# Feed-forward layers: gate and up as seven products per chunk with X stationary, down products as a second phase

**Profiler page.** One profiled execution on the slowest core, in us unless ns is written; L12 is line 12 of the kernel. 1 busy time (PEld: TensorE's weight loads), 2 busy tenths in 40 slices (PEclk: granted clock), 3 DMA queues, 4 the chain that ended last, 5 costly groups with the idle time before them and its releaser, 6 DMA issues.

```text
span 2655.0 us, 41351 instructions
## 1 busy us (share of the span) xinstructions
PE 2600.8 (98%) x17475; PEld 1679.7 (63%) x17475; DVE 905.3 (34%) x2071; ACT 456.3 (17%) x913; POOL 11.0 (0%) x23
## 2 busy tenths in 40 slices
PE   8999999999999999999999999999999999999998
PEld 6777877777778877787788888633333343334333
DVE  2223632232226432234467665422222212221223
ACT  0001410010004300034442224211111101111111
POOL 0000000000000000000000000000000000000000
PEclk9999999999999999999999999999999999999999
DMA  8545244453445334453310103799999999999997
GB/s 269 197 159 206 80 182 179 146 206 143 161 171 190 143 143 158 174 221 126 104 44 4 50 4 115 307 414 420 420 420 417 420 420 412 420 419 419 406 420 297
DMA packets 92058, 637.46 MB, mean 240 GB/s; under 512 B 10680, under 2 KB 10680, under 8 KB 18576
## 3 DMA queue, kind: packets, MB, share of 16 engines
q1 hardware_dynamic: 90288, 629.67, 59.7%
q0 software_dynamic: 1600, 5.38, 0.9%
HBM read 632.38 MB, written 2.62 MB: 239 GB/s over the span
## 4 chain that ended last, share of the span: by engine, by line
PE 95%; DVE 2%; ACT 1%; DMA 1%; issue 1%; DVEq 0%; SPq 0%
PE ps L1367 27%; PE ps L667 23%; PE ps L686 10%; PE ps L901 6%; PE ps L792 4%; PE ps L1325 3%; PE ps L852 2%; PE ps L1305 2%; PE ps L1150 1%; PE ps L1161 1%; PE ps L1166 1%; PE ps L1356 1%; PE ps L948 1%; PE ps L1265 1%; DMA ring<-weights 1%; PE ps L761 1%
## 5 line engine op out<-in xcount | busy, mean ns | idle before, releaser
L667 PE MATMUL ps<-X,ring 128*128 128x256 f32 x2816 | 626.4, 381 | 9.7 <-DMA ring<-weights 6.8
L667 PEld LDWEIGHTS ps<-X,ring 128*128 128x128 f32 x2816 | 537.0, 191 | 117.4 <-issue 44.3
L1367 PE MATMUL ps<-ring,arena 128*64 128x512 f32 (+1 forms) x1248 | 338.4, 593 | 1.0 <-ACT arena L1849 0.7
L1367 PE MATMUL ps<-arena 128*64 128x512 f32 (+1 forms) x1224 | 336.9, 593 | 1.0 <-ACT arena L1849 0.7
L1932 DVE TENSOR_TENSOR arena<-ps,arena 128x256 f32<-128x256 f32 x88 | 37.3, 424 | 624.3 <-ACT arena L1469 624.1
L1367 PEld LDWEIGHTS ps<-ring,arena 128*64 128x64 f32 (+1 forms) x1248 | 111.6, 141 | 179.3 <-issue 171.2
L1367 PEld LDWEIGHTS ps<-arena 128*64 128x64 f32 (+1 forms) x1224 | 111.2, 142 | 174.4 <-issue 168.0
L901 PE MATMUL ps<-arena,ring 128*128 128x256 f32 x784 | 173.0, 380 | 0.0
L1469 ACT ACTIVATE arena<-ps 128x256 f32<-128x256 f32 x88 | 33.6, 383 | 802.1 <-PE ps L667 802.1
L686 PE MATMUL ps<-arena 128*128 128x512 f32 x352 | 165.5, 591 | 0.0
L2590 DVE TENSOR_SCALAR X<-ps 128x256 f32<-128x256 f32 (+1 forms) x64 | 28.8, 449 | 396.2 <-PE ps L1367 396.2
(11 more groups left out here) (520 smaller groups left out, 2771.2 us busy)
## 6 DMA issues: line engine op xcount, KB each, us to landing
ring<-weights SPq DMA_DIRECT2D x366, 1024.0 KB, 7.9
arena<-weights SPq DMA_DIRECT2D x153, 1024.0 KB, 19.8
con<-weights SPq DMA_DIRECT2D x25, 1024.0 KB, 20.8
vec<-weights SPq DMA_DIRECT2D x25, 1024.0 KB, 20.6
vec<-weights SPq DMA_DIRECT2D x25, 512.0 KB, 14.9
con<-weights SPq DMA_DIRECT2D x25, 512.0 KB, 17.7
con<-consts SPq DMA_DIRECT2D x1, 1872.5 KB, 13.8
vec<-vectors SPq DMA_DIRECT2D x1, 1671.5 KB, 16.6
```

Of the source, the lines that this page charges most:

```text
L667: last = mm(dst[:, which, :], w[:, k, f * P:(f + 1) * P], X[:, k, :], start=(k == 0), stop=(k == KD - 1))
L1367: last = mm(put(half), stationary(4 * kq + k), part[:, at:at + 512], start=False, stop=(kq == 1 and k == 3))
```

**Starting point.**

| what | before |
|---|---|
| time, median of 3 runs | 2657.34 us (2656.93 to 2658.84) |
| profiled execution, span | 2655.0 us |
| TensorE matmul busy (PE) | 2600.8 us, 98% of the span |
| VectorE busy (DVE) | 905.3 us, 34% |
| ScalarE busy (ACT) | 456.3 us, 17% |
| share of TensorE in the chain that ended last | 95% |
| of the chain: gate and up matmuls (L667) / down matmuls (L686) | 23% / 10% |
| read from HBM | 632.38 MB, 239 GB/s over the span |

**Reference program.**

```python
def _swiglu(x, wg, wu, wd):
    return (jax.nn.silu(x @ wg) * (x @ wu)) @ wd

for l in range(DEPTH):                      # DEPTH = 2
    h = 0.5 * _swiglu(x, ffn_w_gate[l, 0], ffn_w_up[l, 0], ffn_w_down[l, 0])
    x = _layernorm(ALPHA * x + h, ln_g[l, 0], ln_b[l, 0])
    ...                                     # mixer, layernorm
    h = 0.5 * _swiglu(x, ffn_w_gate[l, 1], ffn_w_up[l, 1], ffn_w_down[l, 1])
    x = _layernorm(ALPHA * x + h, ln_g[l, 2], ln_b[l, 2])
```

**Modification.** Chunk 0 of each network stays a direct product, but with X stationary and the weights moving. The chunks 1 to 10 form gate and up together as one product of X (256 tokens by 1024) with 1024 by 512 weights, again by seven half-size products: each is 4 matmuls with X, or a sum of blocks of X, stationary and 256 weight columns moving. VectorE makes the sums of X once per network, and four sums of weights of 128x1024 per chunk, and joins the seven products in PSUM to the four quarters of the result. The result now has tokens on the partitions, so the gated values are turned by TensorE (four transposes per chunk), copied by ScalarE and kept for all chunks on chip. The down products come as a second phase behind the last chunk, the residual's matmuls moved between the phases. The order of the weight blocks in the ring follows, and the loads of ring slots 2 and 3 are issued ahead of the two tables of constants at the start. The loops on the engines are written out.

```diff
+        TSUM = [area(FIRST_T if n < 3 else LAST_T, 2, 4, D)[0] for n in range(2 * LAYERS)]
+        WSUM = [area((FIRST_T if n < 3 else LAST_T) + 4 * D, 2, 4, 512)[0] for n in range(2 * LAYERS)]
+        CTOK = [area(12288 if n < 3 else 24724, 2, 2, 2, P)[0] for n in range(2 * LAYERS)]
...
+        def ffn_order():
+            gates = [max(3 * j - 1, 0) for j in range(FCH)]
+            return [b for g in gates for b in (g, g + 1)] + [g + 2 for g in gates[1:]] + [FFN_BLOCKS - 1]
...
-                add(("ffn", 2 * l), range(first, first + FFN_BLOCKS))
+                add(("ffn", 2 * l), [first + b for b in ffn_order()])
...
+        G_BANK = [{1: 5, 2: a, 4: 0, 5: 1, 6: 2, 3: 3, 7: 13 - a} for a in ADA_SIDE]
...
+            for s in range(2, 4):
+                sp.dma_start(ring[:, s, :], weights[STORED[s], :, :]).then_inc(slot_loaded[s], 16)
             sp.dma_start(con[:, :], consts).then_inc(con_loaded, 16)
             sp.dma_start(vec[:, :], vectors).then_inc(vec_loaded, 16)
-            for s in range(2, RING):
-                sp.dma_start(ring[:, s, :], weights[s, :, :]).then_inc(slot_loaded[s], 16)
+            for s in range(4, RING):
+                sp.dma_start(ring[:, s, :], weights[STORED[s], :, :]).then_inc(slot_loaded[s], 16)
...
+                def first_chunk():
+                    for h in range(2):
+                        for which in range(2):
+                            w = W(base + which, KD)
+                            if h == 0 and (which or n):
+                                loaded(base + which)
+                            for k in range(KD):
+                                if which == 0:
+                                    columns_in(h, k)
+                                    if n == 0 and h == 0 and k % 4 == 0:
+                                        pe.wait_ge((first_half, slot_loaded[0])[k // 4], 16)
+                                last = mm(ps[:, (5, bank[7])[h], which * T:(which + 1) * T], X[:, k, h * P:(h + 1) * P], w[:, k, :],
+                                          start=(k == 0), stop=(k == KD - 1))
+                            if h:
+                                last.then_inc(block_used, 1)
+                        if h == 0:
+                            last.then_inc(prod_done, 1)
...
+                def product(q, left, right):
+                    for k in range(4):
+                        last = mm(ps[:, bank[q], 0:T], left[:, k, :], right[:, :, k, :], start=(k == 0), stop=(k == 3))
+                    if q == 3:
+                        last.then_inc(block_used, 2)
+                    elif q in (1, 2, 6, 7):
+                        last.then_inc(prod_done, 1)
...
+                def turn_hidden(j, h):
+                    pe.wait_ge(hid_ready, token_half(n, j, h))
+                    if j or h:
+                        pe.wait_ge(ht_ready, token_half(n, j, h) - 1)
+                    if j == 1 and h == 0 and n == 0:
+                        pe.wait_ge(dve_step, DVE_STEP["rv_ready"])
+                    for l in range(2):
+                        last = nc.tensor.transpose(ps[:, 4, l * T + h * P:l * T + (h + 1) * P], HTK[h][:, l, :], ident)
+                    last.then_inc(ht_done, 1)
...
+                def chunk(j):
+                    b = base + 2 * j
+                    w, _ = gate_up(b)
+                    ts = TSUM[n][:, j % 2, :, :].rearrange("p q (w k e) -> p q w k e", w=2, k=4)
+                    if j == 1:
+                        pe.wait_ge(hid_ready, token_half(n, 0, 0))
+                    else:
+                        pe.wait_ge(m_kept, kept(n, j - 1))
+                    loaded(b)
+                    loaded(b + 1)
+                    product(1, X[:, 0:4, 0:P], w[:, :, 0:4, 0:P])
+                    if j == 1:
+                        pe.wait_ge(con_loaded, 16)
+                        if n == 3:
+                            pe.wait_ge(act_step, ACT_STEP["ctx_std"])
+                    turn_hidden(j - 1, 0)
+                    if j == 1 and n:
+                        pe.wait_ge(ada_kept, m)
+                    if j > 1:
+                        pe.wait_ge(c_ready, summed_c(n, j - 1, 0))
+                    product(2, X[:, 4:8, 0:P], w[:, :, 4:8, 0:P])
+                    pe.wait_ge(t_ready, sums_made(n, j))
+                    if j > 1:
+                        pe.wait_ge(c_ready, summed_c(n, j - 1, 1))
+                    product(4, X[:, 4:8, P:2 * P], ts[:, 3, :, :, :])
+                    turn_hidden(j - 1, 1)
+                    if j == 1:
+                        pe.wait_ge(t_ready, sums_made(n, 0))
+                    product(5, S1, ts[:, 0, :, :, :])
+                    if j == 1 and n == 0:
+                        pe.wait_ge(vec_loaded, 16)
+                        pe.wait_ge(ht_ready, 2)
+                        mm(ps[0:HEADS, 4, 0:P], V("rel_bias", 0, HEADS)[0:32, :], C("bucket")[0:32, :],
+                           start=True, stop=True).then_inc(pe_step, 1)
+                    product(6, S2, ts[:, 1, :, :, :])
+                    product(3, S4, w[:, :, 4:8, P:2 * P])
+                    if j == 1:
+                        pe.wait_ge(hid_ready, token_half(n, 0, 1))
+                    product(7, S3X, ts[:, 2, :, :, :])
...
+                def down(c):
+                    slot = base + 2 * FCH + c
+                    hs = HS[:, c % 2, :].rearrange("p (q t) -> p q t", q=4)
+                    h = [HTT[:, c, f, t * P:(t + 1) * P] for t in range(2) for f in range(2)]
+                    w = W(slot, 4)
+                    t = [WSUM[n][:, c % 2, i, :] for i in range(4)]
+                    loaded(slot)
+                    pe.wait_ge(ht_ready, token_half(n, c, 1))
+                    for which, left, right in ((1, h[0], w[:, 0, :]), (2, h[1], w[:, 2, :]), (6, hs[:, 1, :], t[2]), (5, hs[:, 0, :], t[0]),
+                                               (3, hs[:, 3, :], w[:, 3, :]), (7, hs[:, 2, :], t[1]), (4, h[3], t[3])):
                         if which == 6:
-                            pe.wait_ge(sums_ready, S)
-                        last = mm(ps[:, M_BANK[which], :], left, right, start=begins and which in (1, 5, 6), stop=False, skip_group_check=True)
...
+                first_chunk()
...
+                for j in range(1, FCH):
+                    chunk(j)
+                for which, cols in ((7, X[:, 4:8, P:2 * P]), (4, XR), (2, X[:, 0:4, 0:P]), (3, X[:, 4:8, 0:P])):
+                    if which in (7, 2):
+                        pe.wait_ge(c_ready, summed_c(n, FCH - 1, which == 2))
                     for k in range(4):
...
+                turn_hidden(FCH - 1, 0)
+                down(0)
+                turn_hidden(FCH - 1, 1)
+                for c in range(1, FCH):
+                    down(c)
...
-                        act.wait_ge(block_used, used)
-                    if not (isinstance(J, int) and J == 0):
-                        act.wait_ge(hidden_ready, J * 2 + f)
-                    A(SG[:, f, 0, :], ps[:, 5 if early else 4, 0:T], ACT.Silu).then_inc(silu_ready, 1)
...
+                        act.wait_ge(c_ready, summed_c(n, j, h))
+                        gate = CTOK[n][:, h, :, gate_up(base + 2 * j)[1], :]
+                    A(SIL[h], gate, ACT.Silu).then_inc(silu_ready, 1)
+                def turned(j, h):
+                    act.wait_ge(ht_done, token_half(n, j, h))
+                    A(HTT[:, j, :, h * P:(h + 1) * P], ps[:, 4, :].rearrange("p (l t) -> p l t", l=2)[:, :, h * P:(h + 1) * P], ACT.Copy).then_inc(ht_ready, 1)
+                def kept_product(j):
+                    act.wait_ge(prod_done, made(n, j, 1))
+                    A(P1T, ps[:, G_BANK[n][1], 0:T], ACT.Copy).then_inc(m_kept, 1)
...
+                for j in range(1, FCH):
+                    if j > 1:
+                        silu(j - 1, 1)
+                    kept_product(j)
+                    turned(j - 1, 0)
+                    turned(j - 1, 1)
+                    if j == 1 and n == 0:
+                        first_constants()
+                    silu(j, 0)
+                silu(FCH - 1, 1)
+                turned(FCH - 1, 0)
+                turned(FCH - 1, 1)
+                for which, count, copy in ((1, 1, P1K), (7, 6, P7K)):
...
+                def sums13(j, between=None):
+                    b11, b21, b12, b22, t = quarters(j)
+                    for b in (base + 2 * j, base + 2 * j + 1):
+                        dve.wait_ge(slot_loaded[b % RING], 16 * (b // RING + 1))
+                    at = mark(v.tensor_tensor(t[0], b12, b11, ALU.subtract))
+                    if between is not None:
+                        between()
+                    v.tensor_tensor(t[2], b22, b12, ALU.subtract)
+                    return at
+                def sums24(j, at):
+                    b11, b21, b12, b22, t = quarters(j)
+                    dve.wait_ge(dve_chain, at)
+                    at = mark(v.tensor_tensor(t[1], b22, t[0], ALU.subtract))
```

(237 more changed lines are left out.)

114 lines of the change are left out of this document (45 added, 69 removed).

**Predicted.** The prediction took TensorE's instruction stream to bound the feed-forward layers. Removing 69 us of matmuls and adding 24 us of transposes left 45 us less; with 2 us taken off that gain for the start, it gave 2614 us, range 2603 to 2634.

**Effect.** Run time went down by 1.3%.

| what | before | after |
|---|---|---|
| time, median | 2657.84 us (2656.93 to 2658.84, 4 runs) | 2621.29 us (2620.33 to 2623.77, 4 runs) |
| ratio to before | | 0.9866, 95% interval 0.9855 to 0.9878 |
| profiled execution: its time, its span | span 2655.0 us | 2620.62 us, span 2618.8 us |
| TensorE busy | 2600.8 us, 98% | 2551.7 us, 97% |
| VectorE busy | 905.3 us, 34% | 1203.6 us, 46% |

The kernel is 36.5 us faster. VectorE has 298 us more work, and TensorE still sets the time. The chain of waits of the kernel after shows a steady chunk of the second network and the start of the next (columns: start us, us, what). L726 are the seven products, L739 the transposes.

The account below looks back on a forecast made before the run.

Parts of the forecast that it names:

- 69 us of matmuls go: Gate and up on TensorE: ten chunks in each of four networks lose 320 instructions at 0.216 us, 69 us removed.
- 176 transposes cost 24 us: Added TensorE work: 176 transposes of 128 columns at 0.135 us each, 24 us.
- The 0.135 us: Predicted cost per added transpose on TensorE, taken from existing ones as 10.8 / 80.
- VectorE keeps pace in the steady chunks: Steady chunks: VectorE's new work, roughly 9 us against TensorE's 12.6 us per chunk, should not stall TensorE.
- The warning that its 1024-wide sums could take twice as long: Strongest way to a slower kernel: VectorE needs some 14 us per chunk, ending near 2674 us; chance of slower 0.05.
- 2 us taken off the gain for the start: Start: VectorE waits for later weight blocks before gating chunk 0's second half, and small operations share its queue; 2 us lost.

**Why the prediction was right, and where its sum was off.**

The change made the kernel faster because it took matmul time off TensorE, which sets the time: seven products in place of eight in 40 chunks, 320 instructions. With one product of eight instructions put back in each chunk, the kernel took 2688.71 us, 67.4 us more than the changed kernel's 2621.29 us. The gain would have been about 50 us and came to 36.5 us because in the first network TensorE lost some 15 us more than before, waiting for VectorE and running at half clock behind these waits. The prediction said 2614 us, 2603 to 2634; its mechanism was right, and two terms of its sum were mis-sized, in opposite directions.

- *69 us of matmuls go.* Right. 0.216 us per instruction was read off a steady stretch of the kernel before, and the product put back cost 1.73 us per chunk, 0.216 us per instruction, in a steady chunk.
- *176 transposes cost 24 us.* Too much. They take 0.22 us a pair in the chain, 0.11 us each, 19 us in all. The 0.135 us came from dividing a group's busy time by its count. Busy time runs to the end of the last instruction of each short burst, 278 ns behind its start, while in a stream the next instruction starts after 0.11 us. For the new group the same division gives 34.0 / 176 = 0.19 us, and its chain 0.11 us, as they stand between matmuls. The Trainium skill, page "TensorE: Matmul & The Clock Gate", section "Part 4: PE-mode transpose", gives about 275 ns for a 128x128 bf16 transpose in one kernel's context, and says that access latency dominates it. This trace agrees on the duration of one, here of 32-bit data (275 ns in the mean), and shows that it is not what a further one costs.
- *VectorE keeps pace in the steady chunks.* Right. From 340 to 1100 us, where the second to fourth network lie, TensorE waited 0.4 us. VectorE had new sums of 1.22 us and joins of 0.42 us, and in 38 of the 40 chunks it was itself waiting for a product of TensorE ahead of one of its joins. The warning that its 1024-wide sums could take twice as long did not come true.
- *2 us taken off the gain for the start.* This is the step that failed. In the first network TensorE waited 15.7 us for VectorE's gating (the product of silu and the up half), against 2.4 us in the kernel before. The half clock behind the waits (granted 0.57 from 33 to 37 us and 0.50 from 74 to 76 us) cost about 4 us (16 instructions took 5.83 us for 3.62, eight took 3.25 for 1.89, and a pair of transposes 0.69 for 0.38), against about 1.8 us before (32 instructions, 8.86 us for 7.07). That is 15.5 us more than before where the prediction had 2 us. The first network ended later than before: the next stage began at 247.95 us instead of 244.06 us.

By these figures the sum is -69 + 19 + (15.7 - 2.4) + (4.0 - 1.8) = -34.5 us. Behind the fourth network, at the first matmul of the second block, the changed kernel was 34.6 us ahead (1102.21 against 1136.80 us). The remaining 2 us of the 36.5 us measured lie in the second block, which was not changed, and are no more than the spread of the timed runs. That the forecast came within 7.3 us was in part luck: the 5 us too many for the transposes covered part of the 13.5 us that were missing for the start.

Two waits make up 15.0 of the 15.7 us: one of 3.2 us that ended at 32.6 us, and one of 11.8 us that ended at 72.6 us. The prediction did see the first coming (weight blocks that land late at the start, ahead of the gating in VectorE's queue). It missed the second, in which two things met; it did not occur in either run that took one of them away. The first is GpSimd's store of 1.5 MB of bias rows, which the prediction did not look at, since the change does not touch it. The work that feeds it moved behind the fourth product of chunk 1, so it was issued at 37 us instead of 25.7 us and ran until 74 us, over the loads for chunk 4, of which the later then took 30.2 us. The second is the order in VectorE's queue: the sums for chunk j + 1 wait for their blocks ahead of the gating of chunk j - 1. In the kernel before, loads under the store were late as well (17.6 to 22 us), but there the first gating of a chunk stood ahead of the sums. One late block, with VectorE's small operations behind it, cost TensorE a wait of 2.10 us, the next 0.25 us; these are the 2.4 us above.

With the store held back to the down products the loads landed after 5.8 us, and the kernel took 2609.64 us, 11.7 us less than changed. With the gating put ahead of the sums it took 2609.51 us. With both it took 2605.54 us, 50.6 us below the kernel before as measured beside it, where the instruction counts alone gave 50 us.

The two edits are not quite independent: with the gating first, one pair of loads was issued 5.6 us earlier and so escaped the store, which made that run better than expected by its own mechanism. How much of its gain is the order alone was not separated. What the order does is seen at the next late block of that run: it held VectorE for 7.85 us and TensorE for 3.06 us, against 13.05 and 11.84 us in the changed kernel.

Why a store of 1.5 MB needs 37 us, some 42 GB/s, was not tested. From 50 to 52 us, when all packets that moved were the store's, the 16 DMA engines were busy to 0.49 in the mean, and from 62 to 70 us, with the delayed loads beside it, to 0.49 and 0.53. The Trainium skill, page "DMA: Bandwidth & Descriptors", section "Why a DMA increments its semaphore by 16 and not by 1", says that a transfer uses the largest number of engines, up to 16, that divides the slowest dimension of both its sides. The store's slowest dimension has 8 rows on both, which by that rule is 8 of 16 engines, and the share of about a half agrees with it. A load whose parts lie on all 16 engines would then wait for those 8; no run here shows single engines, so this stays an explanation that fits.

**What to carry to other kernels.**

When a change removes work from the engine that sets the time, read the gain from a steady stretch and then walk the first few chunks apart from it: there, transfers are still filling, and a side transfer may move under them. In an in-order queue, put work that the critical engine needs now ahead of anything that waits for a transfer needed later. Cost an added short instruction by its pace within a stream of others, not by a group's busy time over its count.

**What was not expected of the hardware.**

- A 1.5 MB store from 8 partitions took 36.6 to 37.6 us in all six traces, whether beside gate and up or down products, and weight loads of 1 MB issued beside it took 12 to 30 us where 6 us was measured without it.
- A wait of TensorE costs more than its length. After 11.84 us of idling the granted clock was at 0.50, and the 16 matmul instructions and the pair of transposes behind it took 2.5 us more than usual; after the 3.21 us wait eight instructions took 3.25 us instead of 1.89.
